# RMSNorm of a diffusion trunk: mean, root and reciprocal with tokens on partitions, spread by a product with a diagonal

## The chip, the cores and the metric

One core of a Trainium2 chip runs the whole kernel as one program. The time is device microseconds of one execution; lower is better. The kernel before took 3288.97 us, the median of 3 runs (3288.45 to 3289.63).

## The reference, cut to what matters

The model is one inference step of a two-layer trunk over 512 latent and 128 context tokens, 1024 features wide. Each layer has two sublayers, and each of them, as well as the output, begins with an RMS norm over the features of a token:

```
def rmsnorm(x, g):
    y = xf * rsqrt(mean(xf * xf, axis=-1) + EPS)
    return y * g

h = rmsnorm(x, norm1) * (1 + sc1) + sh1
x = x + g1 * mixer_sublayer(h)
h = rmsnorm(x, norm2) * (1 + sc2) + sh2
x = x + g2 * expert_choice_ffn(h)
...
y = rmsnorm(x, final_norm_g)
```

The scale sc and the shift sh are different for the latent tokens and the context tokens. Everything is in f32.

## The kernel before

The activations `x` and `h` lie in SBUF with features on partitions: 128 partitions, 8 blocks of features (KD), and 640 tokens along the free dimension, the 512 latent tokens first and then the 128 context tokens (T = 640, NT = 5 blocks of 128 tokens). The program is a row of stages. Each stage writes the work of its engines in order (one function for SP's DMAs and one each for TensorE, VectorE, ScalarE and GpSimd, which wait for one another by semaphores), and ends in a barrier on all engines, after which its semaphores are cleared. Nothing of the next stage runs before that. The layers are a loop on the device: modulation, norm n1, projections, latent heads, attention, scan, merge, norm n2, router, choice of tokens, experts, and adding the experts' output to x. After the loop the stage `finish` runs the norm nf. The stages share one PSUM tensor `ps` of 8 banks with 512 f32 each.

The norm function makes n1 and n2 in both layers and nf, so five stages in an execution:

- ScalarE squares x, one block of features at a time, into four buffers (`sq`, L408), and waits for TensorE to free them.
- TensorE multiplies a 128x128 matrix of ones, the stationary operand, with each block of squares (L429 for the latent tokens, L430 for the context tokens) and adds the eight blocks up in PSUM. By the ones matrix each of the 128 output partitions gets the sum of its token's squares: the sum comes out already spread over all partitions, as 128x640.
- VectorE turns the sums into means plus EPS (`ms`, L436), ScalarE takes the root (L410) and VectorE the reciprocal (`rstd`, L438), all on 128x640.
- VectorE multiplies each block of x with `rstd` (`xn`, four buffers, L448). ScalarE then makes `h` of the latent tokens (L414), and GpSimd that of the context tokens (L422). A buffer of `xn` is written again when both have used it. In nf, where there is no shift, one VectorE instruction for each block writes `h` (L442), and SP stores the block (L400).
- SP, in n1, starts the first loads of the projections' weights and writes x to HBM (L395), and waits for it. In nf it first waits for four loads of the modulation's weights which the stage before has asked for (L2140), and then for each block of `h`.

Other places that are spoken of: L328 in the modulation are products with 128 stationary and two moving columns; L1827 in the choice of tokens are products with 80 stationary and four moving columns; L1736 in the router turns a table of slots; L1248 and L1396 are GpSimd's and VectorE's work in the scan.

Of the kernel before, what the change touches and what calls it, by code (L numbers as in the profile page):

```python
# [25 lines left out]
ALU = mybir.AluOpType  # L26
# [3 lines left out]
P = 128  # L30
D = 1024
KD = D // P
SAMPLE, PROMPT, CTX = 512, 128, 128
T = SAMPLE + PROMPT
NT = T // P
# [5 lines left out]
EPS = 1e-6  # L41
# [47 lines left out]
@contextmanager  # L89
def stage(nc):  # L90

    with ExitStack() as own:
        sems = []

        def sem(name):
            s = own.enter_context(nc.semaphore(name))
            sems.append(s.num)
            return s

        def sb(name, shape, dt=F32):  # L100
            return own.enter_context(nc.sbuf_tensor(name, shape, dt))

        block = ExitStack()
        b = block.enter_context(nc.Block())
        yield b, sem, sb
        block.close()  # L106
        nc.all_engine_barrier(sems_to_clear=range(min(sems), max(sems) + 1))
# [15 lines left out]
C_ID, C_LE, C_GE, C_ROT, C_BLK, C_ONE, C_SLOT, C_WIN = 0, 128, 256, 384, 512, 640, 768, 768 + SLOTS  # L123
# [26 lines left out]
def build(nc, io):  # L150
    with ExitStack() as whole:
# [29 lines left out]
        with nc.Fori(0, DEPTH) as layer:  # L181
            modulation(nc, io, g, layer)
            with ExitStack() as heads, ExitStack() as tokens:

                in_weights = ExitStack()
                tensor(tokens, "h_hi", [P, KD, T], F32R)
                tensor(tokens, "h_lo", [P, KD, T], F32R)
                tensor(in_weights, "in_raw", IN_RAW, side="right")
                norm(nc, g, "n1", g["gs1"], g["mod"][:, 0:8, :], lambda sp: [load_in(sp, io, g, layer, i) for i in range(IN_RAW[1])],
                     keep=io["x_keep"])  # L190
                tensor(heads, "sx", [P, 4, SXW])
                tensor(heads, "sz", [P, 2, T])
                tensor(heads, "dtr", [P, NT, 8])
                with ExitStack() as attn:
                    tensor(attn, "kt", [P, K_N, KEYS])
                    tensor(attn, "qt", [P, 4, T])
                    tensor(attn, "v", [P, 6, 512])
                    tensor(attn, "cq", [P, 3, T])
                    projections(nc, io, g, layer)
                    in_weights.close()  # L200
                    g["br"] = g["h"][:].rearrange("p (n k) t -> p n k t", n=4)
                    for name, shape in (("qn", [P, 2, T]), ("qr", [P, T]), ("kn", [P, 2, KEYS]), ("mv", [P, 6, 256]),
                                        ("bias", [P, HEADS, 16, GRID_W])):
                        tensor(attn, name, shape)
                    latent_heads(nc, io, g, layer)
                    attention(nc, io, g, layer)
                ssm(nc, io, g, layer)
                heads.close()
                tokens.close()
                merge(nc, io, g, layer)  # L210
            norm(nc, g, "n2", g["gs2"], g["mod"][:, 24:32, :])
            with ExitStack() as moe:
                tensor(moe, "expert_raw", EXPERT_RAW)
# [162 lines left out]
def norm(nc, g, name, gain, shift, fetch=None, store=None, keep=None):  # L376


    ps, x, h, cst = g["ps"], g["x"], g["h"], g["cst"]
    with stage(nc) as (block, sem, sb):  # L380
        sq = sb(name + "_sq", [P, 4, T])
        ms = sb(name + "_ms", [P, T])
        root = sb(name + "_root", [P, T])
        rstd = sb(name + "_rstd", [P, T])
        xn = sb(name + "_xn", [P, 4, T])
        sq_ready, sq_used, ms_ready, root_ready, rstd_ready, xn_ready, h_ready = (
            sem(name + s) for s in ("_sq_ready", "_sq_used", "_ms_ready", "_root_ready", "_rstd_ready", "_xn_ready", "_h_ready"))
        h_prompt_ready, stored, kept = sem(name + "_h_prompt_ready"), sem(name + "_stored"), sem(name + "_x_kept")

        @block.sync  # L390
        def _(sp):
            if fetch:
                fetch(sp)
            if keep is not None:
                sp.dma_start(keep, x[:]).then_inc(kept, 16)  # L395
                sp.wait_ge(kept, 16)
            if store is not None:
                for k in range(KD):
                    sp.wait_ge(h_ready, k + 1)
                    sp.dma_start(store[:, k], h[:, k]).then_inc(stored, 16)  # L400
                sp.wait_ge(stored, 16 * KD)

        @block.scalar
        def _(act):
            for k in range(KD):
                if k >= 4:
                    act.wait_ge(sq_used, k - 3)
                act.activation(sq[:, k % 4], x[:, k], ACT.Square).then_inc(sq_ready, 1)  # L408
            act.wait_ge(ms_ready, 1)
            act.activation(root[:], ms[:], ACT.Sqrt).then_inc(root_ready, 1)  # L410
            if shift is not None:
                for k in range(KD):
                    act.wait_ge(xn_ready, k + 1)
                    act.activation(h[:, k, 0:SAMPLE], xn[:, k % 4, 0:SAMPLE], ACT.Identity,  # L414
                                   bias=shift[:, k, 0:1], scale=gain[:, k, 0:1]).then_inc(h_ready, 1)

        @block.gpsimd
        def _(pool):
            if shift is not None:
                for k in range(KD):  # L420
                    pool.wait_ge(xn_ready, k + 1)
                    pool.tensor_scalar(h[:, k, SAMPLE:T], xn[:, k % 4, SAMPLE:T], gain[:, k, 1:2], shift[:, k, 1:2],  # L422
                                       ALU.mult, ALU.add).then_inc(h_prompt_ready, 1)

        @block.tensor
        def _(pe):
            for k in range(KD):
                pe.wait_ge(sq_ready, k + 1)
                pe.matmul(ps[:, 0, :], cst[:, C_ONE:C_ONE + P], sq[:, k % 4, 0:SAMPLE], start=(k == 0), stop=(k == KD - 1))  # L429
                pe.matmul(ps[:, 1, 0:PROMPT], cst[:, C_ONE:C_ONE + P], sq[:, k % 4, SAMPLE:T],  # L430
                          start=(k == 0), stop=(k == KD - 1)).then_inc(sq_used, 1)

        @block.vector
        def _(v):
            v.wait_ge(sq_used, KD)
            v.tensor_scalar(ms[:], ps[:, 0:2].rearrange("p a b -> p (a b)")[:, 0:T], 1.0 / D, EPS, ALU.mult, ALU.add).then_inc(ms_ready, 1)  # L436
            v.wait_ge(root_ready, 1)
            v.reciprocal(rstd[:], root[:]).then_inc(rstd_ready, 1)  # L438
            v.wait_ge(rstd_ready, 1)
            for k in range(KD):  # L440
                if shift is None:
                    v.scalar_tensor_tensor(out=h[:, k], in0=x[:, k], scalar=gain[:, k:k + 1], in1=rstd[:],  # L442
                                           op0=ALU.mult, op1=ALU.mult).then_inc(h_ready, 1)
                else:
                    if k >= 4:
                        v.wait_ge(h_ready, k - 3)
                        v.wait_ge(h_prompt_ready, k - 3)
                    v.tensor_tensor(xn[:, k % 4], x[:, k], rstd[:], ALU.mult).then_inc(xn_ready, 1)  # L448


def projections(nc, io, g, layer):
# [1684 lines left out]
def finish(nc, io, g):  # L2136

    def wait_mod(sp):
        for n in range(MOD_RAW[1]):
            sp.wait_ge(g["mod_raw_loaded"][n], 16 * (DEPTH * 3 + 1))  # L2140

    norm(nc, g, "nf", g["fin"], None, fetch=wait_mod, store=io["y"])
# [125 lines left out]
```

## Time and profile before

| | |
|---|---|
| median of 3 runs | 3288.97 us |
| profiled execution | 3288.19 us, span 3286.4 us |
| granted TensorE clock, mean | 0.934 |
| TensorE matmul busy | 2875.0 us, 87% |
| VectorE busy | 2116.4 us, 64% |
| ScalarE busy | 1540.3 us, 47% |
| GpSimd busy | 418.2 us, 13% |

The span reaches from the first to the last instruction; the profiled execution's own time is 1.8 us longer. A granted clock of 1.00 is TensorE's upper level (2.4 GHz) and 0.50 its lower (1.2 GHz). PE is TensorE's matmuls and PEld its weight loads, DVE is VectorE, ACT ScalarE, POOL GpSimd. TensorE's instructions overlap, so the time of a group is not its count times the time of one.

The columns of the views: a window has its stretch and length, then for PE, PEld, DVE, ACT and POOL the busy time with the number of instructions in brackets, then the granted clock, the DMA engines' busy share and GB/s; its sum line adds the stretches up. A timeline has start, time, engine, line, operation, output <- inputs, shapes and count, with the idle time before it in square brackets. A group by line and shape has count | busy us, mean ns of one | idle us before it, and what ended that.

### The profile page before, as it was taken

What the parts mean: (1) busy time and instruction counts of PE and PEld (TensorE: products, weight loads), DVE (VectorE), ACT (ScalarE), POOL (GpSimd) and SP (SyncE); (2) the same over time, 40 slices, a digit from 0 to 9 for tenths busy, and PEclk for the clock granted to TensorE, in tenths of its full rate; (3) what the DMA queues carried; (4) which work ended last, traced back from release to release, by engine and by line L of the source; (5) the groups of instructions that cost most, each with busy time, mean ns of one, the idle gap of its engine ahead of it and who ended that gap; (6) DMA issues with size and microseconds to landing.
All of it is one profiled execution on the core that took longest, in us unless ns stands there. A gap on an engine that the chain in (4) does not pass through costs nothing. (4 is left out here: it accounts for less than half of the span.)

```text
span 3286.4 us, 42511 instructions
## 1 busy us (share of the span) xinstructions
PE 2875.0 (87%) x16356; PEld 2197.9 (67%) x16356; DVE 2116.4 (64%) x2674; ACT 1540.3 (47%) x1722; POOL 418.2 (13%) x150
## 2 busy tenths in 40 slices
PE   6797999888876999999588979997979769999994
PEld 3696778777774666666338967786768546666663
DVE  7323646654835998998473246466457379898983
ACT  5311444432322777777263115444322247777771
POOL 0001000000010233433000010000000103333410
PEclk9898999989986999999798989998989879999997
DMA  9321112221706999999572212121226279999994
GB/s 352 118 78 40 55 52 67 61 63 52 262 1 252 368 385 388 388 389 383 198 292 74 65 48 66 52 65 54 68 97 202 81 260 379 387 386 387 391 367 174
DMA packets 378526, 644.69 MB, mean 196 GB/s; under 512 B 13056, under 2 KB 124672, under 8 KB 377472
## 3 DMA queue, kind: packets, MB, share of 16 engines
q1 hardware_dynamic: 372224, 621.59, 52.3%
q0 software_dynamic: 6144, 20.98, 2.8%
q8 instruction: 102, 1.67, 0.2%
q14 instruction: 56, 0.46, 0.0%
HBM read 591.01 MB, written 51.51 MB: 196 GB/s over the span
## 5 line engine op out<-in xcount | busy, mean ns | idle before, releaser
L2049 DVE TENSOR_TENSOR w_lo<-expert_raw,w_hi 128x2048 fp32r<-128x2048 f32 x384 | 868.0, 2287 | 89.9 <-ACT w_hi L1999 89.6
L1999 ACT ACTIVATE w_hi<-expert_raw 128x2048 fp32r<-128x2048 f32 x384 | 736.6, 1920 | 337.8 <-PE ps L1955 277.7
L1953 PE MATMUL ps<-w_hi,xe_hi 128*80 128x512 f32 x1024 | 407.9, 398 | 11.1 <-DVE xe_lo L2054 11.1
L1954 PE MATMUL ps<-w_lo,xe_hi 128*80 128x512 f32 x1024 | 404.6, 395 | 0.0
L1955 PE MATMUL ps<-w_hi,xe_lo 128*80 128x512 f32 x1024 | 400.4, 391 | 0.0
L1921 POOL DMA_INDIRECT h<-tok_rows,rows x32 | 267.1, 8345 | 289.5 <-DMA sum_rows<-h,rows 181.8
L517 PE MATMUL ps<-h_hi,in_w_hi 128*128 128x320 f32 x640 | 200.1, 313 | 41.1 <-DVE h_lo L569 41.1
L1953 PEld LDWEIGHTS ps<-w_hi,xe_hi 128*80 128x80 f32 x1024 | 152.3, 149 | 92.2 <-DVE xe_lo L2054 11.6
L796 PE MATMUL ps<-h_hi,attention_gate_w_hi 128*128 128x320 f32 x640 | 207.4, 324 | 6.5 <-DVE attention_gate_w_lo L783 6.5
L1955 PEld LDWEIGHTS ps<-w_hi,xe_lo 128*80 128x80 f32 x1024 | 152.5, 149 | 86.2 <-issue 1.6
L1953 PE MATMUL ps<-w_hi,hid_hi 128*80 128x512 f32 x512 | 204.0, 398 | 3.3 <-DVE hid_lo L2073 3.3
L1954 PEld LDWEIGHTS ps<-w_lo,xe_hi 128*80 128x80 f32 x1024 | 152.6, 149 | 76.8 <-issue 1.2
L1954 PE MATMUL ps<-w_lo,hid_hi 128*80 128x512 f32 x512 | 203.4, 397 | 0.0
L1955 PE MATMUL ps<-w_hi,hid_lo 128*80 128x512 f32 x512 | 201.1, 393 | 0.0
L1547 PE MATMUL ps<-branch_mix_hi,merge_w_hi 128*128 128x320 f32 x512 | 164.1, 321 | 40.8 <-DVE merge_w_lo L1621 33.9
L518 PE MATMUL ps<-h_lo,in_w_hi 128*128 128x320 f32 x640 | 199.8, 312 | 0.0
L797 PE MATMUL ps<-h_lo,attention_gate_w_hi 128*128 128x320 f32 x640 | 199.5, 312 | 0.0
L798 PE MATMUL ps<-h_hi,attention_gate_w_lo 128*128 128x320 f32 x640 | 199.5, 312 | 0.0
L519 PE MATMUL ps<-h_hi,in_w_lo 128*128 128x320 f32 x640 | 199.3, 311 | 0.0
L563 DVE TENSOR_TENSOR in_w_lo<-in_raw,in_w_hi 128x2048 fp32r<-128x2048 f32 (+1 forms) x24 | 55.1, 2298 | 183.8 <-ACT in_w_hi L581 183.8
L1044 DVE TENSOR_REDUCE row_max<-ps 128x1 f32<-128x640 f32 (+1 forms) x128 | 88.5, 691 | 118.9 <-PE ps L922 118.9
L1549 PE MATMUL ps<-branch_mix_hi,merge_w_lo 128*128 128x320 f32 x512 | 161.7, 316 | 0.0
(300 smaller groups left out, 5803.6 us busy)
## 6 DMA issues: line engine op xcount, KB each, us to landing
expert_raw<-in_exp_w_gate SPq DMA_DIRECT2D x64, 2048.0 KB, 10.8
expert_raw<-in_exp_w_up SPq DMA_DIRECT2D x64, 2048.0 KB, 10.1
expert_raw<-in_exp_w_down SPq DMA_DIRECT2D x64, 2048.0 KB, 11.1
mod_raw<-in_mod_w SPq DMA_DIRECT2D x28, 2048.0 KB, 12.1
in_raw<-in_w_mix SPq DMA_DIRECT2D x20, 1024.0 KB, 5.4
attention_gate_raw<-in_w_in SPq DMA_DIRECT2D x80, 256.0 KB, 3.3
gate_tanh_back<-gate_rows SPq DMA_DIRECT2D x64, 320.0 KB, 3.9
gate_rows<-cq SPq DMA_DIRECT2D x40, 320.0 KB, 2.2
```

The source lines that it names most:

```text
L517: pe.matmul(dst, whi[:, s, k, cols], h_hi[:, k, a:z], start=(k == 0), stop=False)
L518: pe.matmul(dst, whi[:, s, k, cols], h_lo[:, k, a:z], start=False, stop=False)
L519: last = pe.matmul(dst, wlo[:, s, k, cols], h_hi[:, k, a:z], start=False, stop=(k == KD - 1))
L796: pe.matmul(self.out, self.whi[:, m % 3, k, :], self.h_hi[:, kk, toks], start=(kk == 0), stop=False)
L797: pe.matmul(self.out, self.whi[:, m % 3, k, :], self.h_lo[:, kk, toks], start=False, stop=False)
L798: last = pe.matmul(self.out, self.wlo[:, m % 3, k, :], self.h_hi[:, kk, toks], start=False, stop=(kk == KD - 1))
L1921: pool.indirect_dma_start(out=xe[:, e % 2, :], out_offset=None, in_=io["tok_rows"], in_offset=bass.IndirectOffsetOnAxis(rows[:, e:e + 1], ...
L1953: pe.matmul(ps[0:SLOTS, bank, :], hi[:, k, :], whi[:, s, w, :], start=(k == 0), stop=False)
L1954: pe.matmul(ps[0:SLOTS, bank, :], hi[:, k, :], wlo[:, s, w, :], start=False, stop=False)
L1955: last = pe.matmul(ps[0:SLOTS, bank, :], lo[:, k, :], whi[:, s, w, :], start=False, stop=(k == KD - 1))
L1999: act.activation(whi[:, (2 * i + kh) % SPLIT], raw[:, i % RAW, KH * kh:KH * kh + KH], ACT.Copy).then_inc(hi_ready, 1)
L2049: v.tensor_tensor(wlo[:, s], raw[:, i % RAW, KH * kh:KH * kh + KH], whi[:, s].bitcast(F32), ALU.subtract).then_inc(lo_ready, 1)
```

## The change

The sums of squares are taken the other way round. A 128x128 block of squares (128 features by 128 tokens) is now the stationary operand and one column of ones the moving one, so that the sums of 128 tokens come out as one column of PSUM with the tokens on partitions; there are five such columns, in banks 0 to 4. Mean, root and reciprocal are then instructions on 128x5. To bring `rstd` back to every partition along the tokens, VectorE multiplies an identity matrix with it (`diag`, 128x640: five diagonal blocks), and TensorE multiplies the ones matrix with that; the result, `spread`, lies in PSUM banks 6 and 7, and the products with x (L442 and L448) read it there instead of `rstd` in SBUF.

```
@@ -379,12 +379,13 @@
     ps, x, h, cst = g["ps"], g["x"], g["h"], g["cst"]
     with stage(nc) as (block, sem, sb):
         sq = sb(name + "_sq", [P, 4, T])
-        ms = sb(name + "_ms", [P, T])
-        root = sb(name + "_root", [P, T])
-        rstd = sb(name + "_rstd", [P, T])
+        ms, root, rstd = (sb(name + k, [P, NT]) for k in ("_ms", "_root", "_rstd"))
+        diag = sb(name + "_rstd_diagonal", [P, NT, P])
+        spread = ps[:, 6:8].rearrange("p a b -> p (a b)")[:, 0:T]
         xn = sb(name + "_xn", [P, 4, T])
         sq_ready, sq_used, ms_ready, root_ready, rstd_ready, xn_ready, h_ready = (
             sem(name + s) for s in ("_sq_ready", "_sq_used", "_ms_ready", "_root_ready", "_rstd_ready", "_xn_ready", "_h_ready"))
+        diag_ready, spread_done = sem(name + "_diag_ready"), sem(name + "_spread_done")
         h_prompt_ready, stored, kept = sem(name + "_h_prompt_ready"), sem(name + "_stored"), sem(name + "_x_kept")
 
         @block.sync
@@ -426,26 +427,34 @@
         def _(pe):
             for k in range(KD):
                 pe.wait_ge(sq_ready, k + 1)
-                pe.matmul(ps[:, 0, :], cst[:, C_ONE:C_ONE + P], sq[:, k % 4, 0:SAMPLE], start=(k == 0), stop=(k == KD - 1))
-                pe.matmul(ps[:, 1, 0:PROMPT], cst[:, C_ONE:C_ONE + P], sq[:, k % 4, SAMPLE:T],
-                          start=(k == 0), stop=(k == KD - 1)).then_inc(sq_used, 1)
+                for t in range(NT):
+                    last = pe.matmul(ps[:, t, 0:1], sq[:, k % 4, t * P:(t + 1) * P], cst[:, C_ONE:C_ONE + 1],
+                                     start=(k == 0), stop=(k == KD - 1))
+                last.then_inc(sq_used, 1)
+            pe.wait_ge(diag_ready, 1)
+            flat = diag[:].rearrange("p a b -> p (a b)")
+            pe.matmul(spread[:, 0:SAMPLE], cst[:, C_ONE:C_ONE + P], flat[:, 0:SAMPLE], start=True, stop=True)
+            pe.matmul(spread[:, SAMPLE:T], cst[:, C_ONE:C_ONE + P], flat[:, SAMPLE:T], start=True, stop=True).then_inc(spread_done, 1)
 
         @block.vector
         def _(v):
             v.wait_ge(sq_used, KD)
-            v.tensor_scalar(ms[:], ps[:, 0:2].rearrange("p a b -> p (a b)")[:, 0:T], 1.0 / D, EPS, ALU.mult, ALU.add).then_inc(ms_ready, 1)
+            v.tensor_scalar(ms[:], ps[:, 0:NT, 0], 1.0 / D, EPS, ALU.mult, ALU.add).then_inc(ms_ready, 1)
             v.wait_ge(root_ready, 1)
             v.reciprocal(rstd[:], root[:]).then_inc(rstd_ready, 1)
             v.wait_ge(rstd_ready, 1)
+            v.tensor_tensor(diag[:], cst[:, C_ID:C_ID + P].unsqueeze(1).broadcast_to([P, NT, P]),
+                            rstd[:].unsqueeze(2).broadcast_to([P, NT, P]), ALU.mult).then_inc(diag_ready, 1)
+            v.wait_ge(spread_done, 1)
             for k in range(KD):
                 if shift is None:
-                    v.scalar_tensor_tensor(out=h[:, k], in0=x[:, k], scalar=gain[:, k:k + 1], in1=rstd[:],
+                    v.scalar_tensor_tensor(out=h[:, k], in0=x[:, k], scalar=gain[:, k:k + 1], in1=spread,
                                            op0=ALU.mult, op1=ALU.mult).then_inc(h_ready, 1)
                 else:
                     if k >= 4:
                         v.wait_ge(h_ready, k - 3)
                         v.wait_ge(h_prompt_ready, k - 3)
-                    v.tensor_tensor(xn[:, k % 4], x[:, k], rstd[:], ALU.mult).then_inc(xn_ready, 1)
+                    v.tensor_tensor(xn[:, k % 4], x[:, k], spread, ALU.mult).then_inc(xn_ready, 1)
 
 
 def projections(nc, io, g, layer):
```

## Rows read from the trace of the kernel before

**Rows 1.** Windows over the five sums of squares.

```profile
sum 53.45, PE 53.25 PEld 28.54 DVE 0.01 ACT 27.63 POOL 0.00; mean PE 10.65 PEld 5.71 DVE 0.00 ACT 5.53 POOL 0.00
```

**Rows 2.** Windows from `ms` to the first product with x, five norms.

```profile
sum 29.06, PE 0.00 PEld 0.00 DVE 24.89 ACT 3.68 POOL 0.00; mean PE 0.00 PEld 0.00 DVE 4.98 ACT 0.74 POOL 0.00
```

**Rows 3.** Timeline of nf.

```profile
3260.12 0.34 PEld L430 LDWEIGHTS ps<-nf_sq,cst 128*128 128x128 f32 x1 [0.52 <-issue]
...
3260.97 0.64 PE L430 MATMUL ps<-nf_sq,cst 128*128 128x128 f32 x2
...
3261.19 0.55 PEld L429 LDWEIGHTS ps<-nf_sq,cst 128*128 128x128 f32 x2
...
3271.82 4.15 DVE L438 RECIPROCAL nf_rstd<-nf_root 128x640 f32<-128x640 f32 x1 [0.80 <-ACT nf_root L410]
```

**Rows 4.** Windows from the first product with x, n1 and n2.

```profile
sum 35.16, PE 0.00 PEld 0.00 DVE 25.24 ACT 24.93 POOL 31.42; mean PE 0.00 PEld 0.00 DVE 6.31 ACT 6.23 POOL 7.86
```

**Rows 5.** SP's waits in nf: us in total, times, longest.

```profile
SPq L399 <- DVE h L442: 5.7, 1, 5.7
```

**Rows 6.** Timeline of weight loads, end of the modulation, layer 1.

```profile
1706.71 1.86 PEld L328 LDWEIGHTS ps<-cst,mod_rows 4*128 4x128 f32 x16 [0.47 <-issue]
```

**Rows 7.** Windows over the choice of tokens, layer 0.

```profile
1025.30:1036.30 11.00, 10.80 (x80) 10.74 (x80) 8.11 (x16) 0.00 (x0) 0.00 (x0) 0.50 0.00 0
```

**Rows 8.** Timeline of weight loads, router's end and choice, layer 0.

```profile
1021.41 0.61 PEld L1736 LDWEIGHTS ps<-cst,slot 16*128 16x128 f32 x5 [15.31 <-DVE slot L1772]
...
1025.36 10.74 PEld L1827 LDWEIGHTS ps<-tok_info,pick 128*80 128x80 f32 x80 [3.34 <-DVE tok_info L1810]
```

**Rows 9.** Windows at the beginning of the sums.

```profile
87.97:89.03 1.06, 1.06 (x3) 0.58 (x4) 0.00 (x0) 1.06 (x2) 0.00 (x0) 1.00 0.73 65
...
89.03:92.50 3.47, 3.47 (x9) 1.92 (x8) 0.00 (x0) 2.13 (x4) 0.00 (x0) 0.51 1.01 348
...
959.04:959.27 0.23, 0.23 (x1) 0.23 (x2) 0.00 (x0) 0.23 (x1) 0.00 (x0) 1.00 0.00 0
...
1710.38:1710.77 0.39, 0.00 (x0) 0.00 (x0) 0.00 (x0) 0.39 (x2) 0.00 (x0) 0.51 0.00 0
...
2583.81:2584.20 0.39, 0.39 (x1) 0.30 (x2) 0.00 (x0) 0.39 (x1) 0.00 (x0) 1.00 0.00 0
...
3259.10:3263.40 4.30, 4.30 (x8) 2.24 (x9) 0.00 (x0) 2.56 (x4) 0.00 (x0) 0.50 1.05 408
```

**Rows 10.** Groups by line and shape.

```profile
L1394 DVE TENSOR_TENSOR w_dif<-ps,neg_a_cum 128x4 f32<-128x4 f32 x20 | 3.3, 163 | 15.2 <-ACT exp_cum L1223 15.2
...
L1178 ACT ACTIVATE exp_a<-vec 128x8 f32<-128x8 f32 x2 | 0.4, 208 | 6.0 <-PEq L107 6.0
...
L1760 DVE RECIPROCAL aff_rec<-aff_sum 128x5 f32<-128x5 f32 x2 | 0.4, 190 | 0.1
...
L448 DVE TENSOR_TENSOR n_xn<-x,n_rstd 128x640 f32<-128x640 f32 x32 | 25.2, 829 | 4.3 <-POOL h L422 4.1
...
L2054 DVE TENSOR_TENSOR xe_lo<-ps,xe_hi 128x640 fp32r<-128x640 f32 x32 | 26.2, 817 | 0.0
...
L1248 POOL TENSOR_TENSOR c_scaled<-exp_cum,conv 64x256 f32<-64x256 f32 x40 | 26.2, 656 | 933.2 <-ACT exp_cum L1223 763.8 <-PE ps L1305 167.9
```

**Rows 11.** Timeline of VectorE and GpSimd: first n1, then scan.

```profile
104.42 3.03 DVE L448 TENSOR_TENSOR n_xn<-x,n_rstd 128x640 f32<-128x640 f32 x4
...
105.36 2.26 POOL L422 TENSOR_SCALAR h<-n_xn,gs,mod 128x128 f32<-128x128 f32 x1 [104.91 <-DVE n_xn L448]
...
112.69 0.45 POOL L422 TENSOR_SCALAR h<-n_xn,gs,mod 128x128 f32<-128x128 f32 x1
...
698.53 1.34 POOL L1248 TENSOR_TENSOR c_scaled<-exp_cum,conv 64x256 f32<-64x256 f32 x2 [8.91 <-ACT exp_cum L1223]
...
698.57 1.11 DVE L1396 TENSOR_SCALAR seg<-ps,neg_a_cum 128x128 f32<-128x128 f32 x4
```

**Rows 12.** What the products with x (L448) waited for: us, times.

```profile
  POOL h L422: 4.1, 12
```

## The prediction, made before the change was run

> **What bounds the kernel now.** I read the page first: TensorE and VectorE are its busiest engines, but shares of the span are means over stages that stand between barriers on all engines, so the question is how long the changed stage lasts. The norm stage runs five times: n1 and n2 in each of two layers, and nf at the end. I cut each run of it in three by windows, at the first product of the sums, the start of `ms`, and the first product with x.
> - Sums: 53.45 us over the five. TensorE is busy for 53.25 of it and ScalarE for 27.63, so TensorE sets this part [rows 1].
> - Chain of mean, root and reciprocal: 29.06 us, 5.81 each, TensorE idle all through [rows 2]. The timeline shows the largest piece, the reciprocal on 128x640: 4.15 [rows 3].
> - Applying it, in the four norms that have a shift: 35.16 us, in which GpSimd is busy longest, 31.42 [rows 4].
>
> All of this is exposed: no other stage runs beside it, and what stage comes next starts its work after the barrier. For nf I looked at SP's waits: its weights had landed and it still stood 5.7 us for the first `h` [rows 5]. Up to that much could be gained there before the loads of mod_w would hold the first store.
>
> **The sums.** Before, the ones matrix is stationary and the squares stream past: 32 matmul records in a norm for 16 instructions, so each f32 product makes two passes. After, each 128x128 block of squares is loaded as the stationary operand, for one column of ones: 8 x 5 products, 80 weight loads and 80 one-column matmuls. Such a stream goes at the pace of its loads. At the upper clock level the closest row has the same form, f32 loads of 128 columns with two moving columns: 16 loads in 1.86 us, 0.116 each [rows 6]. At the lower level two 128-column loads in a row took 0.55 us where one alone takes 0.34, so 0.21 apart [rows 3]; a stream of 80 loads of 80 columns took 10.74 us, 0.134 each, by columns (128/80) 0.215 [rows 8]. I take 0.2125, the middle of the two, as an estimate for the low level; twice 0.116, 0.232, is its upper bound.
>
> So everything hangs on the clock. That stream of 80 loads, with four moving columns each, had TensorE and its loads busy through 10.8 us, and the granted clock stood at 0.50 (1.2 GHz) from end to end [rows 7]. The new stream has one moving column for each load of 128, less than that. In the sums of before, with 512 and 128 columns moving, the clock stood at 0.5 for 3.5 to 4.3 us of the stream and then rose [rows 9]. I take it that the new sums stay at 1.2 GHz.
>
> The Trainium skill, page "TensorE: Matmul & The Clock Gate", part 1, says that sustained TensorE activity releases the throttle. By that rule the new stream, which has no gaps, would warm up. Rows 7 speak against it: busy without a gap, and never above 1.2 GHz.
>
> One norm at the low level: 79 x 0.2125 = 16.8 to the last load, 0.43 for the last product's way out (the cold 128-column record, 0.64 - 0.21 [rows 3], the nearest) and 0.04 to VectorE: 17.25 us. The upper level is left over at the start for 1.06 us in the first n1, 0.23 and 0.39 in the two n2, and not at all in the second n1 and nf [rows 9]; half of that is saved: 16.7, 17.15, 17.05, 17.25 and 17.25, together 85.4. Before: 53.45. **Term 1: +32.0 us.** The squares hide none of it: ScalarE needs 27.63 us for all, TensorE now sets the pace with 2.1 a block of ten loads.
>
> **The chain.** `ms` on 128x5 out of PSUM: 0.16 (128x4, L1394). `root`: 0.21 (128x8 on ScalarE, L1178). Reciprocal of 128x5: 0.19 (L1760). The product with the diagonal is a tensor-tensor on 128x640 in SBUF: 0.83 (L448) [rows 10]. Between engines and instructions I put 0.03 to 0.06 (estimate). Then the spread: an f32 product over 640 columns with the ones stationary, the form that one k of the sums had. Cold, the first k of nf took from 3259.10 [rows 9] to 3260.97 + 0.64 = 3261.61 [rows 3], 2.51 us. Sum 0.20 + 0.25 + 0.22 + 0.89 + 2.55 = 4.11 against 5.81: 1.70 saved in a norm. **Term 2: -8.5 us.** With the clock up the spread would take about half, and the chain 2.9. VectorE waits for TensorE once more; behind that wait are only the products with x, which need the result. ScalarE's table load for the root lies behind the squares, and the longer sums cover it.
>
> **Applying.** The factor is now read out of PSUM. For VectorE that costs nothing: 128x640 with one operand in PSUM takes 0.817, both in SBUF 0.829 [rows 10]. For GpSimd it may matter. Beside VectorE's first four products, both operands in SBUF, its first 128x128 instruction took 2.26 us; the last one, with VectorE done, 0.45 [rows 11]; and VectorE waited for GpSimd 12 times, 4.1 us in all [rows 12]. In the scan stage GpSimd's two products took 1.34 us, no more than their mean of 0.656, beside VectorE instructions that read PSUM [rows 10, 11]. So I take it that GpSimd is freed. Then this part goes at VectorE's own pace, (3.03 - 0.82)/3 = 0.74 [rows 11]: 7 x 0.74 + 0.82 + 0.85 for the hop and ScalarE's last = 6.85, against 35.16/4 = 8.79. **Term 3: -7.8 us** in four norms. The bounds are 0, if GpSimd stays as it is, and -7.8; I take the latter, since the rows with and without a PSUM operand are both of this kernel.
>
> The Trainium skill, page "SBUF — State Buffer", section "Who interferes with whom", says that a VectorE instruction with two SBUF inputs contends with a GpSimd instruction that reads SBUF. The 2.26 against 0.45 agrees; that one input in PSUM ends it, no norm here shows.
>
> In nf no GpSimd works; its eight products and stores move as a whole.
>
> **Sum.** +32.0 - 8.5 - 7.8 = +15.7 us. The profiled execution took 3288.19 us (span 3286.4), so 3303.9. The median of the runs is 0.78 above it: 3304.7, and I predict 3304.5.
>
> Behind the norms I cost nothing: VectorE, ScalarE and GpSimd work on `h` for over 6 us after TensorE's last product, so the next stage finds it cold before and after; the loads that a next stage asks for come behind the barrier, later by as much.
>
> **Rivals.**
> - *The stream of loads warms the clock.* The price: after a cold stretch as now (3.5 to 4.3 us) the rest at 0.116, about 11.2 a norm, 55.9 in all: +2.5. The chain is then 2.9: -14.6. With term 3 3288.97 + 2.5 - 14.6 - 7.8 = 3269, faster than before. It decides whether loads with one moving column count as work, within the first quarter of each sum. For it: the clock does rise in today's sums. Against: rows 7. 12%.
> - *A load costs half.* Five 128-column loads of the slot table took 0.61 us at 0.50, 0.122 each [rows 8], but these belong to transposes in one pass. Then the sums are 80 x 0.122 = 9.8 a norm, -4.5, and the time 3268. The loads of rows 3 and 6 have the form that is added, and speak against it. 3%.
> - *GpSimd isn't freed*: 7.8 above the forecast, 3312.3. 10%.
> - *One or two norms warm up*, by what runs before them: each gives back a fifth of the way to the first rival, (15.7 + 19.9)/5 = 7.1, so 3290 to 3297. 8%.
>
> **How the numbers follow.** The forecast has 67%: 3301 to 3312 with loads from 0.21 to 0.232 (0.02 x 390 loads = +7.6) and some tenths on the hops. The range, 3290 to 3315, takes in the partial case and most of the GpSimd case. What a measurement of this kernel can tell from no change is about 0.2%, 6.6 us: 3282.4 to 3295.5. Faster: the warm stream and the cheap load, 15%. Same: part of the partial case, 5%. Slower: 80%.
>
> **What would show it.** Right: over the sums the granted clock is 0.50 and each lasts 16.5 to 17.5 us, with the loads 0.21 apart; from `ms` to the first product with x 4.1 us; GpSimd's instructions at 0.45 and no wait of VectorE for them. Wrong: a clock of 1.00 in the sums or sums of some 11 us; then the sign turns.

## The result, and the profile after

The changed kernel takes 3304.35 us (median of 6 runs, 3301.61 to 3305.22), against 3289.30 us for the kernel before on the same chip (median of 6). The ratio is 1.0044, with a 95% interval of 1.0033 to 1.0056: slower, by about 15 us. The forecast was 3304.5 in 3290 to 3315. The profiled execution took 3305.22 us (span 3303.4), 17.0 more than the profiled one of before, and its mean granted clock is 0.924 against 0.934.

The norm stage is cut by the same windows as before. The first fence shows three of the five sums (n1 of both layers and n2 of the second) and the sum line over all five; it answers to [rows 1].

```profile
88.12:105.39 17.27, 17.23 (x80) 17.14 (x80) 0.00 (x1) 6.06 (x8) 0.00 (x0) 0.50 0.76 275
...
1717.34:1734.60 17.26, 17.23 (x80) 17.14 (x80) 0.00 (x0) 6.06 (x8) 0.00 (x0) 0.50 0.77 275
2594.18:2609.31 15.13, 15.09 (x80) 15.00 (x80) 0.00 (x1) 4.64 (x7) 0.00 (x0) 0.58 0.00 1
...
sum 83.81, PE 83.61 PEld 83.18 DVE 0.01 ACT 27.60 POOL 0.00; mean PE 16.72 PEld 16.64 DVE 0.00 ACT 5.52 POOL 0.00
```

The sums went from 53.45 to 83.81 us. PEld, the weight loads, is now as busy as PE: the time of the stream is the time of its loads. The granted clock of the first line is 0.50 from end to end, although TensorE is busy for 17.23 of 17.27 us.

From `ms` to the first product with x (against [rows 2]), and from there to the last `h` of the four norms with a shift (against [rows 4]); the first norm and the sum of each:

```profile
105.39:109.47 4.08, 2.50 (x4) 1.17 (x4) 1.18 (x4) 0.21 (x1) 0.00 (x0) 0.50 0.00 0
...
sum 20.42, PE 12.51 PEld 5.87 DVE 5.90 ACT 1.04 POOL 0.00; mean PE 2.50 PEld 1.17 DVE 1.18 ACT 0.21 POOL 0.00
```

```profile
109.47:116.25 6.78, 0.00 (x0) 0.00 (x0) 5.93 (x8) 5.92 (x8) 3.62 (x8) 0.50 0.00 0
...
sum 27.13, PE 0.00 PEld 0.00 DVE 23.73 ACT 23.70 POOL 14.47; mean PE 0.00 PEld 0.00 DVE 5.93 ACT 5.93 POOL 3.62
```

The chain fell from 29.06 to 20.42 us, the applying from 35.16 to 27.13, and GpSimd's busy time in it from 31.42 to 14.47. The timeline of the first n1 shows each step; it answers to [rows 3] and [rows 11].

```profile
88.12 17.14 PEld L431 LDWEIGHTS ps<-cst,n_sq 128*128 128x128 f32 x80 [2.19 <-ACT n_sq L409]
...
105.39 0.17 DVE L442 TENSOR_SCALAR n_ms<-ps 128x5 f32<-128x5 f32 x1 [18.79 <-PE ps L431]
105.58 0.21 ACT L411 ACTIVATE n_root<-n_ms 128x5 f32<-128x5 f32 x1 [6.70 <-DVE n_ms L442]
105.83 0.19 DVE L444 RECIPROCAL n_rstd<-n_root 128x5 f32<-128x5 f32 x1 [0.27 <-ACT n_root L411]
106.05 0.83 DVE L446 TENSOR_TENSOR n_rstd_diagonal<-cst,n_rstd 128x640 f32<-128x640 f32 x1
...
106.93 2.08 PE L436 MATMUL ps<-n_rstd_diagonal,cst 128*128 128x512 f32 x2 [1.58 <-DVE n_rstd_diagonal L446]
...
108.80 0.63 PE L437 MATMUL ps<-n_rstd_diagonal,cst 128*128 128x128 f32 x2
...
109.47 5.93 DVE L457 TENSOR_TENSOR n_xn<-x,ps 128x640 f32<-128x640 f32 x8 [2.59 <-PE ps L437]
...
110.40 0.45 POOL L423 TENSOR_SCALAR h<-n_xn,gs,mod 128x128 f32<-128x128 f32 x1 [109.95 <-DVE n_xn L457]
```

The three small instructions take 0.6 us together; the longest step of the chain is now the cold spread on TensorE, 106.93 to 109.47. VectorE's eight products run as one group without a gap, where only the first four did in [rows 11].

Added up, from the profiled execution before to the one after:

| part | before | after | change | forecast |
|---|---|---|---|---|
| sums, five norms | 53.45 | 83.81 | +30.4 | +32.0 |
| chain, five norms | 29.06 | 20.42 | -8.6 | -8.5 |
| applying, n1 and n2 | 35.16 | 27.13 | -8.0 | -7.8 |
| nf's products with x | 6.46 | 6.42 | 0.0 | 0 |
| all the rest of the execution | 3164.1 | 3167.4 | +3.4 | 0 |
| profiled execution | 3288.19 | 3305.22 | +17.0 | +15.7 |

The rest is the difference of the rows above from the execution's time. Of its 3.4 us, 3.2 lie between the norms, in stages that the change doesn't touch; the section on the prediction comes back to it.

### The profile page after: what moved, and what is told of

Read it like the earlier page. It is cut to its first block and busy times, and to the rows that moved or that the text cites. A ratio compares the mean times of both kernels' runs of the same rounds, so it can differ in the third digit from the quotient of the medians.

```text
span 3303.4 us, 43036 instructions
## 1 busy us (share of the span) xinstructions
PE 2921.0 (88%) x16616; PEld 2261.3 (68%) x16616; DVE 2096.4 (63%) x2679; ACT 1537.3 (47%) x1722; POOL 400.2 (12%) x150
## 5 line engine op out<-in xcount | busy, mean ns | idle before, releaser
L1557 PE MATMUL ps<-branch_mix_lo,merge_w_hi 128*128 128x320 f32 x512 | 162.4, 317 | 0.0
```

## The experiments

Each kernel was run beside the kernel before on the same chip; the medians of before were 3289.16 us for the two that use the old form of the sums (the old sums first, and the additions with the old chain) and 3288.53 us for the other four.

**The changed kernel again, without an edit**, as the base for the others.

> The changed kernel once more, as it is. The three parts of the norms should come back as in the first profile: sums 83.8 us, chain 20.4, applying 33.6 (five norms, nf's own products included). The first profile is 17.0 us longer than that of before; the norms account for 13.6 of it, and 3.4 lie between them, in stages that the change does not touch. If the 3.4 are an effect of the change, they come again within a few tenths and at the same places; if they are the luck of when TensorE's clock rises and falls, they move by a microsecond or more, and so does the length of the second n2's sums (15.1 in the first profile, the others 16.9 to 17.3).

Measured: 3302.57 us (3302.28 to 3304.07, 4 runs), ratio 1.0044 (1.0029 to 1.0060). Sums 82.29, chain 20.42, applying 27.15. The windows over the sums of the second layer's n1 and over all five:

```profile
1715.57:1731.76 16.19, 16.15 (x80) 16.07 (x80) 0.00 (x0) 5.95 (x8) 0.00 (x0) 0.54 0.83 293
...
sum 82.29, PE 82.09 PEld 81.67 DVE 0.00 ACT 27.47 POOL 0.00; mean PE 16.42 PEld 16.33 DVE 0.00 ACT 5.49 POOL 0.00
```

This same norm took 17.26 at a clock of 0.50 in the execution shown above; here the clock averages 0.54. How much of the upper level is left over when the sums begin differs from one execution to the next in the two n1, and moves the sums by some 1.5 us in all; the second n2 took 15.13 again. Chain and applying repeat to 0.02 us. Between the norms this execution is 2.2 us longer than that of before, where the first was 3.2, and not at the same places: the stretch behind the first n1 is longer by 0.5 instead of 2.4.

**One part alone: the factor in PSUM, everything else as before.** The reciprocal writes its 128x640 result into PSUM banks 6 and 7 instead of SBUF, and the products with x read it there.

```
-        rstd = sb(name + "_rstd", [P, T])
+        rstd = ps[:, 6:8].rearrange("p a b -> p (a b)")[:, 0:T]
...
-            v.reciprocal(rstd[:], root[:]).then_inc(rstd_ready, 1)
+            v.reciprocal(rstd, root[:]).then_inc(rstd_ready, 1)
...
-                    v.tensor_tensor(xn[:, k % 4], x[:, k], rstd[:], ALU.mult).then_inc(xn_ready, 1)
+                    v.tensor_tensor(xn[:, k % 4], x[:, k], rstd, ALU.mult).then_inc(xn_ready, 1)
```

> The kernel before, with one part of the change alone: the reciprocal on 128x640 writes its result to PSUM, banks 6 and 7, and the products with x read it there. My theory (two SBUF inputs of VectorE hold up GpSimd, one in PSUM does not): GpSimd's 32 instructions take 0.45 us each instead of 1.00 in the mean, VectorE no longer waits for them, and each of four norms is 2.0 us shorter: 7.8 us less, about 3281.4. Rival (GpSimd was sped up by the longer sums or by the smaller VectorE work around it, not by where the operand lies): no change, 3289. The sums and the chain stay at 53.5 and 29.1.

Measured: 3282.98 us (11 runs), ratio 0.9981 (0.9972 to 0.9990): 5.6 us less than before by the medians, 3.3 to 9.2 by the interval, which holds the 7.8. The windows over the applying show the term itself, in which nothing else moves, and under them stands what is told of GpSimd's instructions (count: shortest, median, longest in ns):

```profile
sum 27.15, PE 0.00 PEld 0.00 DVE 23.75 ACT 23.73 POOL 14.32; mean PE 0.00 PEld 0.00 DVE 5.94 ACT 5.93 POOL 3.58
```

```profile
L422 POOL TENSOR_SCALAR h<-n_xn,gs,mod x32: 442/448/449, 105.2 to 2598.8; 128x128 f32<-128x128 f32 x32
```

27.15 against 35.16 [rows 4] is -8.0. All 32 of GpSimd's instructions take 0.45, where before the first took 2.26 [rows 11] and the median was 1.10, and VectorE no longer waits for one of them [rows 12]. So the third term comes from the place of one operand, not from the shape of the chain, and it can be had without the rest of the change. The sums (53.75) and the chain (29.11) stay as they were. From here to the changed kernel is the sum of the other two terms: 82.29 - 53.75 + 20.42 - 29.11 = +19.9 us by the windows, and 3302.57 - 3282.98 = +19.6 by the medians.

**Can the clock be brought up by dense work among the loads?** After each five one-column products TensorE also does one product with the ones matrix stationary and 512 columns of squares moving, whose result is not read.

```
-                last.then_inc(sq_used, 1)
+                pe.matmul(ps[:, 5, :], cst[:, C_ONE:C_ONE + P], sq[:, k % 4, 0:SAMPLE], start=True, stop=True).then_inc(sq_used, 1)
```

> The changed kernel, with one f32 product of the ones with 512 columns of squares added after each five one-column products (its result goes to a bank that nobody reads, so this is work for nothing). My theory (the loads are slow because a stream with one moving column leaves the clock at 1.2 GHz): the added columns raise the clock, after some 4 us the loads are 0.11 apart, a block takes 10 x 0.112 + 0.86 = 2.0, and a norm's sums some 18 us in spite of the added work; the chain falls to 2.9, since the clock is still up; all in all about 3304. Rival one (in this form a load takes 0.21 at either level): 10 x 0.213 + 0.86 = 3.0 for a block, sums of 25 a norm, 3340. Rival two (the clock stays down even so): 10 x 0.213 + 1.7 = 3.8 for a block, sums of 31, about 3375.

Measured: 3367.25 us (2 runs), ratio 1.0240 (1.0221 to 1.0258). My theory fell, and the time is close to that of the second rival. The windows over the first n1's sums and over all five, and the timeline of one block:

```profile
87.98:119.11 31.13, 31.09 (x96) 22.28 (x96) 0.00 (x0) 6.06 (x8) 0.00 (x0) 0.50 0.43 153
...
sum 155.01, PE 154.80 PEld 110.77 DVE 0.01 ACT 27.72 POOL 0.00; mean PE 30.96 PEld 22.15 DVE 0.00 ACT 5.54 POOL 0.00
```

```profile
91.99 2.13 PE L431 MATMUL ps<-cst,n_sq 128*128 128x1 f32 x10
...
93.98 2.06 PE L433 MATMUL ps<-n_sq,cst 128*128 128x512 f32 x2
...
95.83 2.13 PE L431 MATMUL ps<-cst,n_sq 128*128 128x1 f32 x10
```

A block takes 3.84 us (91.99 to 95.83), of which the dense product holds the last 1.85, nearly half. The granted clock still stays at 0.50 through 31 us. In the sums of before, where dense products follow one another, it rose after 3.5 to 4.3 us [rows 9]. What it is in the one-column products that keeps the clock down, no run here takes apart.

**Does a load cost less at the upper level, and does a stream of loads keep that level?** The old sums run first, into PSUM banks 5 and 6, and their result is not read; the new ones follow with the clock up.

```
             for k in range(KD):
                 pe.wait_ge(sq_ready, k + 1)
+                pe.matmul(ps[:, 5, :], cst[:, C_ONE:C_ONE + P], sq[:, k, 0:SAMPLE], start=(k == 0), stop=(k == KD - 1))
+                pe.matmul(ps[:, 6, 0:PROMPT], cst[:, C_ONE:C_ONE + P], sq[:, k, SAMPLE:T], start=(k == 0), stop=(k == KD - 1))
+            for k in range(KD):
                 for t in range(NT):
```

`sq` has eight buffers here and in the two experiments that follow, and ScalarE's waits for a free one go.

> The changed kernel, with the sums of the kernel before put ahead of the one-column products in each norm; their result is not read, so they only keep TensorE at work with 640 moving columns a block until the clock is up. The dense products alone did not raise the clock in e2, so this asks the two questions apart: does a load cost 0.11 where the clock is up, and does the stream of loads keep the clock up? My theory (a load costs two cycles a column at the granted clock, and a stream with one moving column cannot hold the upper level): about 10.6 us for the old sums, in which the clock rises after some 4 us; then the loads are 0.11 apart for the 3 to 4 us that the clock stays up, some 30 of them, and 0.213 for the other 50, so 14 us for the second part and about 24.8 for a norm's sums, 125 in all, 42 more than in the changed kernel: about 3345. Rival one (loads keep the clock up once it is there): 9.4 for the second part, sums of 20, 3322. Rival two (0.213 whatever the clock): 17.3, sums of 28, 3361.

Measured: 3338.25 us (2 runs), ratio 1.0145 (1.0125 to 1.0166), between the two rivals and 7 below my figure; the sums take 122.28 where I expected 125. The windows over the first n1's sums, cut where the clock rises (93.87), where the old sums end (99.62) and where the clock falls (104.11):

```profile
88.18:93.87 5.69, 5.69 (x10) 3.04 (x11) 0.00 (x0) 5.62 (x8) 0.00 (x0) 0.50 0.96 289
93.87:99.62 5.75, 5.75 (x23) 3.13 (x21) 0.00 (x0) 0.00 (x0) 0.00 (x0) 1.00 1.06 413
99.62:104.11 4.49, 4.49 (x43) 4.49 (x42) 0.00 (x0) 0.00 (x0) 0.00 (x0) 1.00 0.39 163
104.11:112.83 8.72, 8.68 (x42) 8.60 (x41) 0.00 (x1) 0.00 (x0) 0.00 (x0) 0.50 0.00 0
```

Both questions are answered by one norm. In the third stretch, at the upper level, the starts of the loads lie 0.112 us apart; in the fourth, at the lower, 0.213. (A window also counts the loads that its edges cut, so its time divided by its count comes out a little lower: 0.107 and 0.210.) It is the same stream of the same instructions: a load's price follows the granted clock. And the clock fell in the middle of it, with TensorE busy without a gap on either side. In the other four norms it fell there too, after some 28 to 35 of the 80 loads (41 here), so one-column products do not hold the level that dense products had won. The rise, too, came later here than in [rows 9]: after 5.69 us of the old sums.

**A version with fewer loads.** If the loads are what costs, the squares should be added up before TensorE sees them. VectorE, which is idle then, adds each four blocks of squares to one, and TensorE does 2 x 5 one-column products instead of 8 x 5; chain and applying as in the changed kernel.

```
-            for k in range(KD):
-                pe.wait_ge(sq_ready, k + 1)
+            for i, k in enumerate((0, 4)):
+                pe.wait_ge(sq_added, 3 * (i + 1))
...
+            adds = Count(sq_added)
+            for k in (0, 4):
+                for to, other in ((k, k + 1), (k + 2, k + 3), (k, k + 2)):
+                    if other % 2:
+                        v.wait_ge(sq_ready, other + 1)
+                    adds.link(v, v.tensor_tensor(sq[:, to], sq[:, to], sq[:, other], ALU.add))
```

> The changed kernel, with VectorE, idle during the sums, adding the squares of four blocks before TensorE takes them: 6 additions on 128x640, and 20 loads in a norm instead of 80. My theory (the price of the change is 60 loads too many at 0.213): VectorE's last addition ends some 6.9 us after ScalarE's first square, then ten loads at 0.213 and the way out, so `ms` starts after about 9.6 us; it was 18.1 in the changed kernel and 11.4 in the one before. Chain 4.1 and applying 6.8 as in the changed kernel. That is 42 us below the changed kernel and about 26 below the one before: 3263. Rival (the price lies in the one-column form itself, a fixed stay at the low clock or a way out that is longer, not in the number of loads): sums shrink by less than half of that, and the time stays above 3280.

Measured: 3262.05 us (3260.95 to 3264.06, 5 runs), ratio 0.9919 (0.9905 to 0.9932): 26.5 us under the kernel before and 40.5 under the changed one. By the traces 9.5 of the 26.5 are saved from the first square to `ms` (47.88 us in five norms, 57.38 before), 8.6 in the chain and 8.0 in the applying. The timeline of nf:

```profile
3238.31 5.13 ACT L408 ACTIVATE nf_sq<-x 128x640 f32<-128x640 f32 x8 [26.50 <-PEq L107]
...
3241.03 4.26 DVE L445 TENSOR_TENSOR nf_sq<-nf_sq 128x640 f32<-128x640 f32 x5 [0.50 <-ACT nf_sq L408]
3242.76 2.21 PEld L430 LDWEIGHTS ps<-cst,nf_sq 128*128 128x128 f32 x10 [11.17 <-DVE nf_sq L445]
...
3245.34 2.21 PEld L430 LDWEIGHTS ps<-cst,nf_sq 128*128 128x128 f32 x10 [0.37 <-DVE nf_sq L445]
...
3247.75 0.16 DVE L447 TENSOR_SCALAR nf_ms<-ps 128x5 f32<-128x5 f32 x1 [2.46 <-PE ps L430]
...
3251.84 6.42 DVE L456 SCALAR_TENSOR_TENSOR h<-x,fin,ps 128x640 f32<-128x640 f32 x8 [2.60 <-PE ps L436]
```

`ms` starts 9.44 us after the first square (3238.31 to 3247.75) and the first product with x 4.09 later. VectorE's last addition, 3245.29, now sets when TensorE can end; only the second group of ten loads is still exposed.

**Is the new chain worth its diagonal, once the sums are short?** The same additions with the old chain: ones matrix stationary, two groups of squares moving, mean, root and reciprocal on 128x640, and the factor in PSUM as in the second experiment.

```
+            for i, k in enumerate((0, 4)):
+                pe.wait_ge(sq_added, 3 * (i + 1))
+                pe.matmul(ps[:, 0, :], cst[:, C_ONE:C_ONE + P], sq[:, k, 0:SAMPLE], start=(i == 0), stop=(i == 1))
+                pe.matmul(ps[:, 1, 0:PROMPT], cst[:, C_ONE:C_ONE + P], sq[:, k, SAMPLE:T],
+                          start=(i == 0), stop=(i == 1)).then_inc(sq_used, 1)
```

> e3 with the other half of the change taken back: VectorE adds the squares in groups of four as in e3, but TensorE multiplies the two groups with the ones as stationary operand, and mean, root and reciprocal are on 128x640 again, with the reciprocal written to PSUM. What is left of the difference to e3 is the chain with tokens on partitions and the spread by the diagonal. My theory (that part of the change is worth what it was worth in the changed kernel, 1.74 us a norm): `ms` starts 9.6 us after ScalarE's first square (9.4 in e3), the chain takes 5.8 instead of 4.1, and the time is some 9.5 us above e3: 3271.5. Rival (with two cold products in a row the old form of the sums is cheaper than 20 loads, and pays for its chain): 3262 as e3 or less.

Measured: 3269.29 us (3268.31 to 3270.08, 4 runs), ratio 0.9937 (0.9920 to 0.9953). The timeline of nf:

```profile
3240.91 5.13 ACT L407 ACTIVATE nf_sq<-x 128x640 f32<-128x640 f32 x8 [25.77 <-PEq L107]
...
3245.37 2.08 PE L428 MATMUL ps<-nf_sq,cst 128*128 128x512 f32 x2 [10.72 <-DVE nf_sq L439]
...
3247.95 2.01 PE L428 MATMUL ps<-nf_sq,cst 128*128 128x512 f32 x2
...
3250.29 0.82 DVE L441 TENSOR_SCALAR nf_ms<-ps 128x640 f32<-128x640 f32 x1 [2.39 <-PE ps L429]
...
3251.91 4.16 DVE L443 RECIPROCAL ps<-nf_root 128x640 f32<-128x640 f32 x1 [0.80 <-ACT nf_root L409]
3256.11 4.05 DVE L447 SCALAR_TENSOR_TENSOR h<-x,fin,ps 128x640 f32<-128x640 f32 x5
```

From `ms` to the first product with x this kernel needs 29.11 us in its five norms, the version above 20.42; from the first square to `ms` it needs 46.65 against 47.88. The difference is 7.5 us by the traces and 7.2 between the medians, or 6.6 when each is taken against the kernel before on its own chip. I had expected 9.5: the old form of the sums was 1.2 us shorter and not 1 longer, because in four of the five norms the clock rose while they ran (in nf at 3249.76), where the one-column products above stood at 0.50 in all five. In the fifth norm it did not rise, and there the old form was 0.2 us longer. So tokens on partitions do pay for their diagonal, when they don't have to be bought with 40 loaded blocks; the other 19.9 us under the kernel before come without them.

## Why the prediction was right

The time came out 0.2 us from the forecast, and the mechanism is the one that the forecast rests on, but the closeness is in part luck.

- **The stream stays cold.** The step that decided the sign: that TensorE, busy without a gap, would be left at 0.50, because the stream of 80 loads in the choice of tokens was [rows 7]. It held in all five norms: once down, the clock did not rise again before the sums ended. The experiment with the old sums first shows it from the other side: even a clock that is up comes down in such a stream. The rule of the Trainium skill that sustained TensorE activity releases the throttle (page "TensorE: Matmul & The Clock Gate", part 1) would have given the rival of 3269; this trace contradicts it for this stream, with TensorE busy for 17.23 of 17.27 us at 0.50.
- **The price of a load.** It was put at 0.2125, between [rows 3] and [rows 8]; the starts lie 0.213 apart at the lower level (17.14 / 80 = 0.214 with the last load's own length). The first n1 took 17.27, the cold norm of the working 17.25. At the upper level the starts lie 0.112 apart. The 0.116 of [rows 6] divides the whole time by 16, so it has the last load's length in it too; the starts lie 0.11 apart there as well.
- **What is left over at the start** was the mis-sized piece of the first term. The forecast took it from the beginnings of the old sums [rows 9]: 0.39 us in the second n2, where 2.39 us were granted and 22 loads passed, so that the norm took 15.13, not 17.05, and fell outside the 16.5 to 17.5 that were to show the forecast right; and 1.06 in the first n1, where none was left. Together the term came out at +30.4 instead of +32.0, and at +28.8 in the second execution.

```profile
2594.18:2596.57 2.39, 2.39 (x22) 2.39 (x22) 0.00 (x0) 2.39 (x4) 0.00 (x0) 1.00 0.00 0
2596.57:2609.31 12.74, 12.70 (x61) 12.61 (x60) 0.00 (x1) 2.25 (x4) 0.00 (x0) 0.50 0.00 1
```

These are the windows over that n2 of the changed kernel, cut at the clock's fall: the loads stand 0.11 apart before it and 0.21 after.

- **The chain**: 4.08 a norm against 4.11, in all five. Its pieces came from rows of the same form or one close to it, only the hops between engines were estimates, and no piece was off by more than 0.01 us.
- **Applying**: 6.78 against 6.85. The uncertain step was to carry GpSimd's pace over from a stage where VectorE reads PSUM [rows 11]. One operand of two in PSUM was enough, as the experiment on that part alone shows.
- **nf**: SP's wait for the first `h` grew, as the longer sums say it must.

```profile
SPq L400 <- DVE h L451: 10.2, 1, 10.2
```

That is 4.5 us more than in [rows 5], with SP idle for all of it, so the loads of mod_w, which had landed by then, hid none of the norm's delay.

- **What was not forecast** is the +3.4 us of the rest. The four stretches from the end of one norm to the first square of the next take 3067.2 us together in the kernel before, 3070.4 and 3069.4 in the two executions of the changed one, and 3060.7 to 3069.0 in the five experiments. All of these kernels have the same code there. The traces' record of the granted clock shows where the difference comes from: in these stretches the clock stood at the lower level for 356.4 us before, for 361.2 and 358.7 in the two executions of the changed kernel, and for 343.0 to 356.2 in the experiments. Put in order of that time, the eight executions are also in order of the length of these stretches, but for two whose times differ by 0.2 us, and each us more at the lower level goes with about half a us more. That the change itself moves these phases is not shown: with norms longer still, the dense products among the loads and the old sums first have the shortest of all (3060.7 and 3065.4). The three terms alone gave +13.7 (30.4 - 8.6 - 8.0), 2 below the forecast, and the rest covered it: part of the close hit is luck.

## What to carry to other kernels

Swapping the stationary and the moving operand turned the cost of these sums from columns moved into blocks loaded. Before doing so, count the 128-column f32 loads, two for each product, at 0.21 us each, the price at the lower clock, which such a stream did not leave here; and add up what can be added elsewhere first. Small shapes on VectorE and ScalarE are worth a spread by a diagonal (4.08 against 5.81 us here), but that gain has to be weighed against what the new layout costs ahead of it. And when a change bundles several effects, run each alone: 8 us of what was gained here, by a factor read from PSUM so that GpSimd keeps its pace, needed four changed lines of the old kernel.

## What was not expected of the hardware

- Dense products that hold nearly half of TensorE's time, one after each five one-column products, didn't raise the granted clock in 31 us (1.2 GHz throughout), while such products one behind another did after 3.5 to 4.3 us [rows 9], and after 5.69 us with the old sums first.
- The granted clock fell from 1.00 to 0.50 within an unbroken stream of one-column products, at 104.11 us with the old sums ahead and at 2596.57 us in the changed kernel, and the loads' spacing doubled with it.
- GpSimd's 128x128 instruction goes from up to 2.26 us to 0.45 when one of VectorE's two operands moves from SBUF to PSUM. The Trainium skill (page "SBUF — State Buffer", section "Who interferes with whom") names a VectorE instruction with two SBUF inputs as one that contends with a GpSimd instruction that reads SBUF. The two runs agree with that.
